# Regrouping the modulation tiles that run between the projection blocks of a two-layer mixer

## The edit

The plan of the 36 modulation tiles is written out by hand: 14 batches of two or three tiles in place of 18 batches of two. Before, blocks 7 to 22, 24 and 26 had two tiles each. Now blocks 7, 9, 11, 13, 16, 18, 20 and 22 have three, blocks 14, 15, 21, 23, 25 and 27 have two. The order of the tiles, their number and the matmuls of each are as before; so are the slots of the ring.

```diff
+BATCHES = {7: 3, 9: 3, 11: 3, 13: 3, 14: 2, 15: 2, 16: 3, 18: 3, 20: 3, 21: 2, 22: 3, 23: 2, 25: 2, 27: 2}
...
     rest = ([(0, GATE, k) for k in range(DT)] + [(1, SHIFT, k) for k in range(DT)]
             + [(1, SCL, k) for k in range(DT - on_dve)])
-    single = GATE1_AT - DT
-    plan = {b: [rest.pop(0) for _ in range(2)] for b in range(OPEN[0], GATE1_AT)
-            if rest and (b < single or (b - single) % 2)}
+    plan = {b: [rest.pop(0) for _ in range(n)] for b, n in BATCHES.items()}
     assert not rest
```

## The computation

```python
def mixer_layer(x, xc, c_act, cc_act, norm_g, w_ada, b_ada, w_in, ...):
    h, gate = modulate(x, norm_g, (c_act @ w_ada + b_ada)[:, None, :])
    hc, gate_c = modulate(xc, norm_g, cc_act @ w_ada + b_ada)
    u = h @ w_in
    uc = hc @ (w_in[:, :OFF_MEM_END] if last else w_in)
    ...   # convolution, RG-LRU and attention branches
    x = x + gate * (jnp.concatenate([y_conv, y_lru, y_attn], axis=-1) @ w_out)
    if not last:
        ...
        xc = xc + gate_c * (jnp.concatenate([yc_conv, yc_lru, yc_attn], axis=-1) @ w_out)
    return x, xc
```

## Where the time went without the edit

| | |
|---|---|
| time, median of 3 runs | 1241.3 us (1240.75 to 1241.37) |
| the profiled execution's own time | 1241.5 us |
| its span in the trace | 1239.7 us |
| TensorE matmuls (PE) busy | 1198.3 us, 97% |
| VectorE (DVE) busy | 852.1 us, 69% |
| ScalarE (ACT) busy | 555.6 us, 45% |
| DMA, mean over the span | 191 GB/s |
| modulation matmuls of the plan (L663) | 288 records, 34.6 us busy |
| mean granted TensorE clock | 0.995 |

### Its profile

The page is one execution under the profiler, slowest core; times in us unless marked ns, Lnnn a source line. Parts: engine busy times, 40 slices in busy tenths (PEclk is TensorE's granted clock), DMA queues, the critical chain, the costliest instruction groups (busy, mean ns, idle before and its releaser), DMA issues.

```text
span 1239.7 us, 16341 instructions
## 1 busy us (share of the span) xinstructions
PE 1198.3 (97%) x6518; PEld 958.5 (77%) x6518; DVE 852.1 (69%) x1291; ACT 555.6 (45%) x873; POOL 10.2 (1%) x13
## 2 busy tenths in 40 slices
PE   2899999999999999999999999999999999999996
PEld 1556777767778788886888887988978988899885
DVE  5444546767656677663768998695899977657664
ACT  5222446662224434454442222454865455575542
POOL 0000100000000000000000001000000000000000
PEclk9999999999999999999999999999999999999998
DMA  9999856556753442221538887444432634325552
GB/s 335 350 348 348 257 200 250 204 204 241 277 215 133 144 162 84 69 68 68 197 122 350 324 329 261 128 140 135 138 106 77 222 136 149 122 100 202 189 171 68
DMA packets 80892, 236.32 MB, mean 191 GB/s; under 512 B 9392, under 2 KB 54192, under 8 KB 59440
## 3 DMA queue, kind: packets, MB, share of 16 engines
q1 hardware_dynamic: 80816, 235.27, 53.9%
HBM read 230.54 MB, written 2.10 MB: 188 GB/s over the span
## 4 chain that ended last, share of the span: by engine, by line
PE 88%; SPq 4%; DMA 4%; DVE 2%; ACT 2%; issue 0%; DVEq 0%; ACTq 0%
PE psum_block L837 20%; PE psum_block L838 20%; PE psum_block L839 20%; PE psum_block L834 5%; SPq L609 3%; PE psum_ada L663 3%; PE psum_block L835 2%; DMA raw<-in_w_ada 2%; PE psum_scores L919 1%; PE psum_scores L906 1%; PE psum_scores L939 1%; PE psum_scores L869 1%; PE psum_ada L710 1%; DMA bd<-in_w_ada 1%; DMA glu<-in_w_ada 1%; PE psum_misc L966 1%
## 5 line engine op out<-in xcount | busy, mean ns | idle before, releaser
L837 PE MATMUL psum_block<-h_parts,w_hi 128*128 128x512 f32 (+1 forms) x1408 | 494.3, 351 | 0.3 <-DVE h_parts L1413 0.3
L838 PE MATMUL psum_block<-h_parts,w_hi 128*128 128x512 f32 (+1 forms) x1408 | 485.3, 345 | 0.0
L839 PE MATMUL psum_block<-h_parts,w_lo 128*128 128x512 f32 (+1 forms) x1408 | 485.3, 345 | 0.0
L1421 DVE TENSOR_TENSOR w_lo<-raw,w_hi 128x1024 fp32r<-128x1024 f32 x210 | 254.6, 1223 | 257.8 <-ACT w_hi L1061 257.7
L1061 ACT ACTIVATE w_hi<-raw 128x1024 fp32r<-128x1024 f32 x210 | 220.1, 1056 | 413.5 <-PE psum_block L839 354.4
L837 PEld LDWEIGHTS psum_block<-h_parts,w_hi 128*128 128x128 f32 x1408 | 266.6, 189 | 51.5 <-issue 16.8
L838 PEld LDWEIGHTS psum_block<-h_parts,w_hi 128*128 128x128 f32 x1408 | 266.8, 189 | 33.5 <-issue 2.6
L839 PEld LDWEIGHTS psum_block<-h_parts,w_lo 128*128 128x128 f32 x1408 | 266.7, 189 | 32.4
L1706 DVE SCALAR_TENSOR_TENSOR Y<-glu,small,Y 128x512 f32<-128x512 f32 (+1 forms) x240 | 130.4, 612 | 0.0
L834 PE MATMUL psum_block<-h_parts,w_hi 128*128 128x512 f32 x240 | 84.8, 399 | 0.0
L835 PE MATMUL psum_block<-h_parts,w_lo 128*128 128x256 f32 x240 | 67.4, 281 | 0.0
(11 more groups left out here) (228 smaller groups left out, 1349.1 us busy)
## 6 DMA issues: line engine op xcount, KB each, us to landing
raw<-in_w_blocks SPq DMA_DIRECT2D x105, 1024.0 KB, 4.9
raw<-in_w_ada SPq DMA_DIRECT2D x71, 1024.0 KB, 7.0
glu<-in_w_ada SPq DMA_DIRECT2D x10, 1024.0 KB, 9.9
bd<-in_w_ada SPq DMA_DIRECT2D x10, 1024.0 KB, 9.5
qreg<-in_w_blocks SPq DMA_DIRECT2D x8, 896.0 KB, 11.6
kv<-in_w_ada SPq DMA_DIRECT2D x5, 1024.0 KB, 11.9
Y<-in_xT SPq DMA_DIRECT2D x8, 512.0 KB, 7.8
T<-in_xT SPq DMA_DIRECT2D x16, 256.0 KB, 7.0
```

Of the source, the lines that this page charges most:

```text
L837: mm(ps[:, cols], hi, hh[:, k, t], start=(at == 0), stop=False)
L838: mm(ps[:, cols], hi, hl[:, k, t], start=False, stop=False)
L839: last = mm(ps[:, cols], lo, hh[:, k, t], start=False, stop=(at == DT - 1))
L1421: V.tensor_tensor(wl[:, u % 4, 0:n], raw_of(item)[:, cols], wh[:, u % 4, 0:n].bitcast(F32), ALU.subtract).then_inc(*C.up("lo", u))
```

## A guess before measuring

TensorE, busy 97% of the span, was taken as the bound. Waits for third tiles of 40 us in seven batches and 3 in block 22, less 1 for switches, gave +42 us: 1283 us, between 1272 and 1296.

## Measured

The edit cost 4.9% of the run time.

| | before | changed |
|---|---|---|
| time, median of 4 runs each | 1241.34 us | 1301.65 us |
| ratio | | 1.0486, 95% interval 1.0472 to 1.0499 |
| span of the profiled execution | 1239.7 us | 1299.5 us |
| TensorE matmuls busy | 1198.3 us | 1215.9 us |
| mean granted TensorE clock | 0.995 | 0.976 |

The change costs 60.3 us. In the changed kernel the batch's matmul is L662 (L663 before), the block's are L836 to L838, the high part L1060, the low part L1420, and the issue of loads L608.

The account below looks back on a forecast made before the run.

Parts of the forecast that it names:

- The direction: Whole kernel: slower than before, chance 0.93; within 0.2% 0.04, faster by over 0.2% 0.03.
- the third tile's slot: Batches of three at block ends: third load waits for block b + 2's weights to be split; TensorE stands about 5.8 us.
- 7 waits of 5.8 us and one of 2.8: TensorE before third tiles: seven batches directly behind their block wait 5.8 us each; block 22, partly hidden by scores, 2.8 us.
- The sum is 40 + 3 - 1 = +42 us: TensorE's path: seven waits 40 us, block 22's wait 3, switches saved 1; +42 us, with no slack behind to return it.
- The saving of four switches, 0.8 us: TensorE between block and batch: four switches less, each worth about 0.20 us, save about 0.8 us.

## Looking back

### Why the prediction was wrong

The forecast was 1283 us, between 1272 and 1296; measured were 1301.65. The direction and the cause of the wait were right, and the sum put one term at nothing: what TensorE loses after each wait.

- **Cause: the third tile's slot.** The prediction said that, with three slots, the third tile's load must wait for the weights of block b + 2 to be split, which waits for the last matmul of block b. The wait for the slot held: in the changed kernel the low part at block 7's end is over at 165.68 us, the third tile's load is issued at 165.70, and TensorE idles 5.00 us for it. What holds the slot longest is the block's last matmul in blocks 7, 18, 20 and 22 only; in blocks 9, 11 and 13 the high part stands behind LRU work of ScalarE, and in block 16 the low part behind other work of VectorE. With the third tiles' loads left out (their matmuls reading the second tile's data), the kernel took 1241.27 us, the time of the kernel before: the whole cost hangs on the third load. With the tiles of five of the eight batches of three put ahead of the weights in the order of loads, it took 1262.0 us with the same loads, so it is the ring's order and not the amount of data.
- **Size of the wait.** Forecast were 7 waits of 5.8 us and one of 2.8, 43.4 us (the prediction writes 7 x 5.8 = 40.6 as 40); the trace has 41.7 us in eight waits: 2.45 us in block 22 and 4.50 to 6.53 us in the others. That the sum is good to 2 us is partly luck, as single waits lie from 1.3 us below the forecast to 0.7 us above it: the waits behind ScalarE's LRU work (5.92 to 6.53) are longer than forecast, while block 16's is 4.50 as its batch itself begins late, after 1.65 us of waiting for VectorE.
- **The step that failed: "The sum is 40 + 3 - 1 = +42 us".** It assumed that TensorE goes on at its old pace when the tile has come, so it put the cost behind a wait at nothing. TensorE doesn't: with each of the eight waits the granted clock fell to half (1.2 GHz; 0.50 or 0.51 while the third tile ran), the third tile took 1.93 or 1.94 us where one takes 1.06 or 1.07 at full clock, and the block's matmuls behind it were charged 0.43 us each instead of 0.23 until the clock was back. That is 17.6 us of longer busy time (1215.9 against 1198.3 us), 2.2 us a wait. With matmuls of constants run in the gaps, so that TensorE never stood idle while the loads stayed as late as they were, the clock stayed at 1.00 and the kernel took 1285.3 us. With the 17.6 us added, the forecast of 1283 us would have been about 1301.
- **The same in the Trainium skill.** The Trainium skill, "TensorE: Matmul & The Clock Gate", section "HAM oscillation — how this bites in real kernels", tells of a kernel whose groups of matmuls wait for their next load, and whose clock falls in each wait, so that every group begins at half rate and the price is paid once for each wait. This case's trace agrees: eight waits, eight third tiles of 1.93 or 1.94 us.
- **The saving of four switches, 0.8 us.** The prediction counted 0.8 us for four switches less between block and batch. It isn't seen: without the third loads the kernel with fewer batches was within 0.9988 to 1.0008 of the kernel before; a saving of that size is inside the interval, and so is none.

The main cause of the measured +60.3 us is therefore the late third load: 41.7 us of waiting for it, and 17.6 us of longer busy time at the half clock that the waiting brings with it. Together they are 59.3 of the 59.8 us by which the span in the trace grew.

### What to carry to other kernels

In a ring of n slots, count for each load which item must leave its slot first, and when; a batch that takes one more slot than come free early turns a hidden load into a wait in each round, and which load in the round is the late one is a matter of order. Price a wait of the matmul engine at its length and then at what the next microseconds cost at half the clock: here 5.2 us of waiting (41.7 / 8) cost 7.4 (59.3 / 8). If the load can't come sooner, let the late one be that of the consumer with most slack.

### What the runs showed of the hardware that was not expected

A wait of 2.45 us in block 22 of the changed kernel was enough to bring the half clock: the granted clock stood at 1.00 until the wait ended, and the third tile then ran at 0.51, in 1.94 us. With the tiles of five other blocks loaded ahead of their weights, the wait in block 22 was 2.23 us, and the clock stayed at 1.00: the third tile took 1.06 us. The two lines of the timeline, the changed kernel's first:

```profile
428.59 1.94 PE L662 MATMUL psum_ada<-raw,cstat 128*32 128x512 f32 x8 [2.45 <-DMA raw<-in_w_ada]
```

```profile
390.87 1.06 PE L665 MATMUL psum_ada<-raw,cstat 128*32 128x512 f32 x8 [2.23 <-DMA raw<-in_w_ada]
```

The return to full speed varied too. Behind the wait of 6.53 us of block 9 two block matmuls were slow throughout, behind the 5.00 us of block 7 eight. The length of a wait alone doesn't tell what it costs afterwards.
